# Opening transfers in two halves of x and one whole weight load, and dt's product cut in two

## The chip, the cores and the metric
The kernel runs as one program on all 8 cores of one Trainium2 chip. Its time is the device time of the slowest core in microseconds; the time before is the median of three runs. Durations of single instructions come from one profiled execution, read on its slowest core (core 7) unless another is named.

## The reference, cut to what matters
One layer of a streaming encoder works on 512 tokens of width 1024 in float32. `h = rmsnorm(x)`; `proj = h @ w_in`, whose columns are gates, z, xBC, dt, q, k, v and the pooling input; three mixers (a state-space scan with a short causal convolution on xBC, windowed attention, pooling); each is projected, gated and summed; `x + merged @ w_out`; then a squared-ReLU MLP of width 4096 and a last rmsnorm. The change touches the opening of the first product alone: the columns B of xBC (two tiles of 128 features, b0 and b1), and dt (16 columns). RMSNorm's factor per token is applied to the products' results, so the products start from x times norm1's weight, and the squares of x are summed beside them.

## The kernel before, in words
Each core owns 64 tokens, and computes what it needs of the tokens before them. x lies transposed in SBUF as `x_raw`, 8 tiles (k) of 128 features by 512 tokens. In HBM a partition's 8 tiles lie behind one another, so k tiles in one transfer are rows of k times 2 KB.

**The weights** are one stream of 1 MB loads (`wstream`, rows of 8 KB per partition), issued by SyncE (L414) into a ring of 12 slots and, later, 6 more. A load waits for the slot that it reuses. The stream order is fixed; its last two loads come in parts (L434). Load 0 holds b0's and b1's weights, one half of its row each.

**The opening on SyncE** (L420, L397): the k 0 to 3 parts of load 0 (`load_b(0)`, 512 KB in rows of 2 KB), x's tile 0, tile 1 and tiles 2 to 3, the rest of load 0 (`load_b(1)`), x's tiles 4 to 5, 6 and 7, then the stream. ScalarE's queue issues `vec` (44 KB) and `wdt` (dt's weights, 64 KB, L941); GpSimd's issues small constants.

**Split products.** The first products are made of three float32r products: ScalarE rounds a unit of weights (`hi`, L915, unit 0 and 1 are load 0's halves) and each x tile (`xh`, L954); VectorE makes the remainders (`lo`, L1130; `xl`, L1177); TensorE multiplies hi by xh, hi by xl and lo by xh (L517 to L519). ScalarE squares each x tile (L950), VectorE adds the squares (L1169 to L1173). In the opening TensorE takes one k tile at a time for both b0 and b1 (L552 to L559): 48 matmuls. Until they can start it multiplies a matrix of ones (L549, 34 times, each in the trace as two records). Behind the 48 come the sum of squares against ones (L563, L565), and dt's product of all 8 k (L572).

GpSimd waits for every part of x, copies the own tokens (L450) and issues further constants.

**The rest** runs as one long list on TensorE: keys and values, q, the convolution's features, z, gates, scan, output, and from about 160 us the MLP, whose products read the ring directly (L496, L862) and wait for their loads. The end is the last product's halves added, squared, normalised and stored.

Of the kernel before, what the change touches and what calls it, by code (L numbers as in the profile page):

```python
# [25 lines left out]
P = 128  # L26
# [38 lines left out]


N_CONST = 7
X_PARTS = [(0, 1), (1, 2), (2, 4), (4, 6), (6, 7), (7, 8)]

LAST_PARTS = [(0, 2), (2, 3), (3, 4)]  # L70

# [131 lines left out]
def build(nc, xw, xtok, wstream, wdt, vecs, grps, rows, nfrow, relb, onehot, poolw, eye, later, upto, tokmask, kmask, rcnt,  # L203
          out):
    with ExitStack() as ctx:
# [132 lines left out]
        def sems(*names):  # L338
            return [sem(n) for n in names]
# [4 lines left out]
        acc_free = sems("acc_free0", "acc_free1")  # L344

        x_loaded = [sem(f"x_loaded{n}") for n in range(len(X_PARTS))]
        first_loaded, window_half_used = sems("first_loaded", "window_half_used")
        vec_loaded, wdt_loaded, eye_loaded, const_loaded, rel_loaded, x_kept, bias_loaded, last_loaded, pool_loaded = sems(
            "vec_loaded", "wdt_loaded", "eye_loaded", "const_loaded", "rel_loaded", "x_kept", "bias_loaded", "last_loaded", "pool_loaded")

# [42 lines left out]
        @block.sync  # L393
        def _(sp):
            def load_x(n):
                part = slice(*X_PARTS[n])
                sp.dma_start(x_raw[:, part, :], xw[:, part, :]).then_inc(x_loaded[n], 16)  # L397

            def load_w(n):
                freed = FREED[n]  # L400
                if freed == AFTER_XS5:
                    sp.wait_ge(split_used, UNIT_OF["xs", 5] + 1)
                elif freed == AFTER_ATT:
                    sp.wait_ge(att_o, 1)
                elif freed == AFTER_HALF:
                    sp.wait_ge(window_half_used, 1)
                elif freed == AFTER_ALL:
                    sp.wait_ge(split_used, len(UNITS))
                elif freed in SPLIT_LOADS:
                    sp.wait_ge(lo_ready, max(i for i, u in enumerate(UNITS) if u[0] == freed) + 1)  # L410
                elif freed is not None:
                    sp.wait_ge(light_used, light_count(freed))
                if n < LOADS - 2:
                    sp.dma_start(slot(n), wstream[n]).then_inc(w_loaded[SLOT[n]], 16)  # L414


            def load_b(part, loaded):

                tiles_of = lambda a: a.rearrange("p (b k) -> p b k", b=B_TILES)
                sp.dma_start(tiles_of(ring[:, 0, part * D:(part + 1) * D]), tiles_of(wstream[0])[:, :, part * D // 2:(part + 1) * D // 2])\  # L420
                    .then_inc(loaded, 16)

            load_b(0, first_loaded)
            for n in range(3):
                load_x(n)
            load_b(1, w_loaded[0])
            for n in range(3, len(X_PARTS)):
                load_x(n)
            for n in STREAM[1:]:
                load_w(n)  # L430
            for at, (first, end) in enumerate(LAST_PARTS):
                part = slice(first * PANEL, end * PANEL)
                for n in (LOADS - 2, LOADS - 1):
                    sp.dma_start(slot(n)[:, part], wstream[n, :, part]).then_inc(last_loads[at], 16)  # L434
            sp.wait_ge(out_ready[0], 1)
            sp.wait_ge(out_ready[1], 1)
            sp.dma_start(out[:, 0:PANEL], x3_n[0:OWN, :]).then_inc(out_stored, 16)
            sp.wait_ge(out_stored, 32)
# [33 lines left out]
        def _(pe):  # L472
# [41 lines left out]
            def feature_k(unit, acc, k, column):  # L514

                hi, lo = unit_parts(unit, column, column + P)
                pe.matmul(ps[:, acc % 2, :], hi, xh[:, k, :], start=(k == 0), stop=False)  # L517
                pe.matmul(ps[:, acc % 2, :], hi, xl[:, k, :], start=False, stop=False)  # L518
                return pe.matmul(ps[:, acc % 2, :], lo, xh[:, k, :], start=False, stop=(k == KT - 1))  # L519
# [25 lines left out]


            pe.wait_ge(set_ready, 1)
            for _ in range(34):
                pe.matmul(ps[:, DT_BANK, 0:P], ones[:], ones[:], start=True, stop=True)  # L549


            for k in range(KT):  # L552
                pe.wait_ge(xl_ready, k + 1)
                pe.wait_ge(lo_ready, U_B + k // 4 + 1)
                for b in range(B_TILES):
                    column = (4 * b + k % 4) * P
                    mm = feature_k(U_B + k // 4, b, k, column)
                if k % 4 == 3:
                    mm.then_inc(split_used, 1)  # L559

            pe.wait_ge(sum_ready, 1)
            for column, first in [(c, c * P) for c in range(TOK_TILES)] + [(R_MID0, T - BAND)]:
# [3 lines left out]
                               start=True, stop=True)  # L566
            mm.then_inc(rtok_ps, 1)

            pe.wait_ge(wdt_ready, 1)
            for k in range(KT):  # L570
                j = k % 4 * DT_COLS
                mm = pe.matmul(ps[j:j + DT_COLS, DT_BANK, :], wdt_n[:, k, :], x_raw[:, k, :], start=(k < 4), stop=(k >= 4))  # L572
            mm.then_inc(dt_ps, 1)

            pe.wait_ge(rel_loaded, 64)
            pe.matmul(ps[0:AH, REL_BANK, 0:RELS], relb_sb[0:32, :], onehot_sb[0:32, :], start=True, stop=True)
# [326 lines left out]
        def _(act):  # L903
            own = Order(act, act_own)

            def hi(unit):

                load, half = UNITS[unit]
                if unit == 0:
                    act.wait_ge(first_loaded, 16)  # L910
                else:
                    act.wait_ge(w_loaded[SLOT[load]], times_loaded(load))
                if unit >= SPLITS:
                    act.wait_ge(split_used, unit - SPLITS + 1)
                nc.scalar.copy(w_parts[:, unit % SPLITS, 0, :], slot(load)[:, half * D:(half + 1) * D]).then_inc(hi_ready, 1)  # L915
# [22 lines left out]


            act.dma_start(vec[:], vecs).then_inc(vec_loaded, 16)  # L940
            act.dma_start(wdt_raw[:], wdt).then_inc(wdt_loaded, 16)  # L941
            act.wait_ge(set_ready, 1)
            nc.scalar.activation(std[:, R_ANY:R_ANY + 1], eps[:], ACT.Sqrt)
            hi(0)
            act.wait_ge(vec_loaded, 16)

            def square(k):
                if k >= 4:
                    act.wait_ge(dve_own, k - 3)
                nc.scalar.activation(sq[:, k % 4, :], x_raw[:, k, :], ACT.Square).then_inc(sq_ready, 1)  # L950

            for k in range(KT):
                act.wait_ge(x_loaded[next(n for n, part in enumerate(X_PARTS) if k < part[1])], 16)
                nc.scalar.activation(xh[:, k, :], x_raw[:, k, :], ACT.Identity, scale=vec[:, V_N1 + k:V_N1 + k + 1])\  # L954
                    .then_inc(xh_ready, 1)
                if k >= 1:
                    square(k - 1)
                if k == 3:
                    hi(1)
            square(KT - 1)  # L960
            hi(2)
            hi(3)
# [160 lines left out]
        def _(dve):  # L1123
# [37 lines left out]
            dve.wait_ge(vec_loaded, 16)  # L1161
            dve.wait_ge(wdt_loaded, 16)
            dve.tensor_tensor(wdt_n[:, :, 0:HEADS], wdt_raw[:], spread(vec, V_N1, [[1, KT], [0, HEADS]]), ALU.mult).then_inc(wdt_ready, 1)
            lo(0)

            def add_squares(k):
                dve.wait_ge(sq_ready, k + 1)
# [4 lines left out]
                else:  # L1172
                    dve.tensor_tensor(msum[:], msum[:], sq[:, k % 4, :], ALU.add).then_inc(sum_ready, 1)  # L1173

            for k in range(KT):
                dve.wait_ge(xh_ready, k + 1)
                dve.scalar_tensor_tensor(out=xl[:, k, :], in0=x_raw[:, k, :], scalar=vec[:, V_N1 + k:V_N1 + k + 1],  # L1177
                                         in1=xh[:, k, :].bitcast(F32), op0=ALU.mult, op1=ALU.subtract).then_inc(xl_ready, 1)
                if k >= 1:
                    add_squares(k - 1)  # L1180
                if k == 3:
                    lo(1)
            add_squares(KT - 1)
            lo(2)
            dve.wait_ge(eye_loaded, 16)
# [331 lines left out]
```

## Time and profile before
| what | value |
|---|---|
| median of 3 runs (lowest, highest) | 253.28 us (252.88, 253.64) |
| profiled execution: time, span of core 7 | 252.21 us, 250.2 us |
| spans of cores 0 to 7 | 247.3, 248.5, 245.7, 248.3, 245.2, 248.8, 246.5, 250.2 us |
| TensorE busy, of core 7's span | 229.3 us, 92% |
| bytes moved by DMA, mean rate | 78.06 MB, 312 GB/s |
| ScalarE, VectorE busy | 30%, 41% |

The execution's time is 2.0 us over its span: start and end that the span leaves out. The page's busy shares are means over stages that differ; the 40 slices and the windows show the stages. DMA share is the mean busy share of 16 DMA engines; a value about 1.00 says that packets were under way on all of them, not how fast.

### The profile page before, as it was taken

How to read it: one execution, taken by the hardware profiler on the slowest of the kernel's cores; microseconds unless marked ns; L12 is line 12 of the kernel's file. 1: busy time of each engine (PE TensorE's matmuls, PEld its weight loads, DVE VectorE, ACT ScalarE, POOL GpSimd, SP SyncE). 2: the span in 40 equal slices, each digit the busy share in tenths (PEclk: the TensorE clock that was granted, in tenths of full speed). 3: DMA queues.
4: the chain of work that ended last, by engine and by line, in shares of the span. 5: the costliest groups of instructions: out<-in, count | busy, mean ns of one | idle time of the engine just before them, and what ended most of it. 6: DMA issues, size and time to landing. Idle time of an engine off the chain costs nothing.

```text
span 250.2 us, 3085 instructions; the slowest of 8 cores (245.2 to 250.2 us)
## 1 busy us (share of the span) xinstructions
PE 229.3 (92%) x1234; PEld 130.2 (52%) x1234; DVE 102.2 (41%) x179; ACT 74.4 (30%) x129; POOL 12.8 (5%) x27
## 2 busy tenths in 40 slices
PE   7799999999999999999999999999999998555890
PEld 7776587785573867656754353664332322112330
DVE  0389748699679046770617255212110010010003
ACT  2379344954177226121211064003000000000002
POOL 4005322000000000000000000000000000000000
PEclk9999999999999999999999999999999999999997
DMA  6999999999999999999999999999999999999801
GB/s 115 260 344 341 313 313 318 327 331 346 326 342 344 358 339 343 338 359 326 358 339 296 335 329 350 341 346 344 330 355 337 346 339 348 341 320 345 233 23 42
DMA packets 13278, 78.06 MB, mean 312 GB/s; under 512 B 1968, under 2 KB 2096, under 8 KB 4560
## 3 DMA queue, kind: packets, MB, share of 16 engines
q1 hardware_dynamic: 12144, 76.68, 91.0%
q0 software_dynamic: 752, 0.93, 2.7%
q8 instruction: 10, 0.16, 0.4%
q10 hardware_dynamic: 368, 0.24, 0.3%
q14 instruction: 4, 0.03, 0.0%
HBM read 77.20 MB, written 0.26 MB: 310 GB/s over the span
## 4 chain that ended last, share of the span: by engine, by line
PE 77%; DMA 17%; SPq 2%; DVE 1%; ACT 1%; issue 0%; DVEq 0%
PE ps L496 28%; DMA ring<-wstream 13%; PE ps L517 7%; PE ps L519 7%; PE ps L518 7%; PE ps L862 6%; DMA x_raw<-xw 4%; PE ps L711 3%; PE ps L483 2%; PE ps L484 2%; PE ps L485 2%; SPq L420 2%; PE ps L600 1%; PE ps L700 1%; PE ps L572 1%; PE ps L639 1%
## 5 line engine op out<-in xcount | busy, mean ns | idle before, releaser
L517 PE MATMUL ps<-xh,w_parts 128*128 128x512 f32 x80 | 32.3, 403 | 2.5 <-DVE xl L1177 2.5
L519 PE MATMUL ps<-xh,w_parts 128*128 128x512 f32 x80 | 31.2, 391 | 0.0
L518 PE MATMUL ps<-xl,w_parts 128*128 128x512 f32 x80 | 31.2, 390 | 0.0
L496 PE MATMUL ps<-ring,xn 128*64 128x512 f32 x128 | 29.1, 597 | 0.0
L496 PE MATMUL ps<-ring,h_t 128*64 128x512 f32 x112 | 25.3, 595 | 3.8 <-DMA ring<-wstream 3.8
L862 PE MATMUL ps<-more,hid_t 128*64 128x512 f32 x64 | 22.4, 598 | 3.9 <-DMA ring<-wstream 3.4
L1130 DVE TENSOR_TENSOR w_parts<-ring,w_parts 128x1024 fp32r<-128x1024 f32 x18 | 21.8, 1222 | 9.4 <-ACT w_parts L915 9.3
L1142 DVE SCALAR_TENSOR_TENSOR cacc<-pre,vec,cacc 128x512 f32<-128x512 f32 x30 | 22.5, 751 | 7.2 <-ACT cacc L926 6.5
L862 PE MATMUL ps<-ring,hid_t 128*64 128x512 f32 x64 | 22.1, 597 | 3.0 <-DMA ring<-wstream 3.0
L915 ACT CAST w_parts<-ring 128x1024 fp32r<-128x1024 f32 x18 | 18.7, 1043 | 16.7 <-DMA ring<-wstream 13.1
L1397 DVE TENSOR_SCALAR hid_tok<-ps 128x512 f32<-128x512 f32 x4 | 2.8, 692 | 41.9 <-PE ps L496 41.9
L1108 ACT ACTIVATE hid_t<-ps 128x512 f32<-128x512 f32 x4 | 2.4, 597 | 57.6 <-PE ps L848 57.6
L517 PEld LDWEIGHTS ps<-xh,w_parts 128*128 128x128 f32 x80 | 15.0, 188 | 8.2 <-DVE xl L1177 3.9
L496 PEld LDWEIGHTS ps<-ring,h_t 128*64 128x64 f32 x112 | 8.1, 137 | 19.1 <-issue 19.1
L496 PEld LDWEIGHTS ps<-ring,xn 128*64 128x64 f32 x128 | 8.7, 137 | 16.0 <-issue 15.9
L519 PEld LDWEIGHTS ps<-xh,w_parts 128*128 128x128 f32 x80 | 15.0, 188 | 3.3
L518 PEld LDWEIGHTS ps<-xl,w_parts 128*128 128x128 f32 x80 | 15.0, 188 | 2.8
L1136 DVE TENSOR_TENSOR pre<-ps,rinv 128x512 f32<-128x512 f32 x10 | 6.8, 687 | 21.1 <-PE ps L519 19.8
L862 PEld LDWEIGHTS ps<-more,hid_t 128*64 128x64 f32 x64 | 6.2, 136 | 17.2 <-issue 17.2
L926 ACT ACTIVATE cacc<-pre,vec 128x512 f32<-128x512 f32 x10 | 8.0, 811 | 14.4 <-DVE pre L1136 14.4
L931 ACT ACTIVATE conv<-cacc 128x512 f32<-128x512 f32 x10 | 6.2, 630 | 16.2 <-DVE cacc L1142 16.2
L549 PE MATMUL ps<-ones 128*128 128x128 f32 x68 | 9.7, 313 | 1.4 <-DVE pre L1159 1.4
(254 smaller groups left out, 291.3 us busy)
## 6 DMA issues: line engine op xcount, KB each, us to landing
ring<-wstream SPq DMA_DIRECT2D x54, 1024.0 KB, 25.6
more<-wstream SPq DMA_DIRECT2D x14, 1024.0 KB, 23.1
ring<-wstream SPq DMA_DIRECT2D x4, 512.0 KB, 18.1
x_raw<-xw SPq DMA_DIRECT2D x4, 256.0 KB, 10.0
x_raw<-xw SPq DMA_DIRECT2D x2, 512.0 KB, 10.7
ring<-wstream SPq DMA_DIRECT2D x4, 256.0 KB, 23.2
bias<-relv_sb POOLq DMA_DIRECT2D x8, 48.0 KB, 7.0
poolw_sb<-poolw POOLq DMA_DIRECT2D x1, 256.0 KB, 7.7
```

The lines of the kernel that those rows point to most:

```text
L496: mm = pe.matmul(ps[c * OWN:(c + 1) * OWN, bank, 0:width], x_of(k), slot(load)[:, at:at + width], start=(k == first), stop=(k == last))
L517: pe.matmul(ps[:, acc % 2, :], hi, xh[:, k, :], start=(k == 0), stop=False)
L518: pe.matmul(ps[:, acc % 2, :], hi, xl[:, k, :], start=False, stop=False)
L519: return pe.matmul(ps[:, acc % 2, :], lo, xh[:, k, :], start=False, stop=(k == KT - 1))
L549: pe.matmul(ps[:, DT_BANK, 0:P], ones[:], ones[:], start=True, stop=True)
L711: pe.matmul(ps[:, 4 + g, :], btok[0:rows_n, n % 2, :], xwd[0:rows_n, n % 2, :], start=(c == 0), stop=(c == TOK_TILES - 1)).then_inc(state_ ...
L862: mm = pe.matmul(ps[c * OWN:(c + 1) * OWN, MLP_BANK, :], hid_t[:, n // 2 % 2, block, own_side], slot(load)[:, block * PANEL:(block + 1) * ...
L915: nc.scalar.copy(w_parts[:, unit % SPLITS, 0, :], slot(load)[:, half * D:(half + 1) * D]).then_inc(hi_ready, 1)
L926: nc.scalar.activation(cacc[:, n % 2, :], pre[:, n % 2, HALO:], ACT.Identity, bias=vec[:, V_CB + tile:V_CB + tile + 1], scale=vec[:, V_CW ...
L1130: dve.tensor_tensor(w_parts[:, unit % SPLITS, 1, :], slot(load)[:, half * D:(half + 1) * D], w_parts[:, unit % SPLITS, 0, :].bitcast(F32), ...
L1136: dve.tensor_tensor(pre[:, n % 2, HALO:], ps[:, acc % 2, :], rinv[:], ALU.mult).then_inc(acc_free[acc % 2], 1)
L1142: ins = dve.scalar_tensor_tensor(out=cacc[:, n % 2, :], in0=pre[:, n % 2, tap:tap + T], scalar=vec[:, V_CW + TAPS * tile + tap:V_CW + TAPS ...
```

## The change
The eight opening transfers of x and load 0, and `wdt`'s, become four, all on SyncE's queue: x's tiles 0 to 3 (1 MB, rows of 8 KB), `wdt`, load 0 whole (1 MB, rows of 8 KB), x's tiles 4 to 7. `wdt` leaves ScalarE's queue. The order on the engines follows: ScalarE makes xh of four tiles, one square, hi of units 0 and 1, one square, then the other tiles; VectorE likewise. TensorE multiplies ones 20 times instead of 34 (into another bank), makes dt's product of k 0 to 3, multiplies ones 12 times more, then b0 over k 0 to 3 (first everything with hi, then with lo), b1 the same, then k 4 to 7 as before; dt's product of k 4 to 7 stays behind the sum of squares. The number of matmuls of the 48 and of dt's 8 is unchanged.

```diff
-X_PARTS = [(0, 1), (1, 2), (2, 4), (4, 6), (6, 7), (7, 8)]
+X_PARTS = [(0, 4), (4, 8)]
+HALF_X = KT // 2
...
-            def load_b(part, loaded):
-
-                tiles_of = lambda a: a.rearrange("p (b k) -> p b k", b=B_TILES)
-                sp.dma_start(tiles_of(ring[:, 0, part * D:(part + 1) * D]), tiles_of(wstream[0])[:, :, part * D // 2:(part + 1) * D // 2])\
-                    .then_inc(loaded, 16)
-
-            load_b(0, first_loaded)
-            for n in range(3):
-                load_x(n)
-            load_b(1, w_loaded[0])
-            for n in range(3, len(X_PARTS)):
-                load_x(n)
+            load_x(0)
+            sp.dma_start(wdt_raw[:], wdt).then_inc(wdt_loaded, 16)
+            load_w(0)
+            load_x(1)
             for n in STREAM[1:]:
...
-            for _ in range(34):
-                pe.matmul(ps[:, DT_BANK, 0:P], ones[:], ones[:], start=True, stop=True)
-
-
-            for k in range(KT):
+            def keep_busy(times):
+                for _ in range(times):
+                    pe.matmul(ps[:, RTOK_BANK, 0:P], ones[:], ones[:], start=True, stop=True)
+
+            keep_busy(20)
+
+
+            def dt_part(ks):
+                for k in ks:
+                    j = k % 4 * DT_COLS
+                    mm = pe.matmul(ps[j:j + DT_COLS, DT_BANK, :], wdt_n[:, k, :], x_raw[:, k, :], start=(k < 4), stop=(k >= 4))
+                return mm
+
+            pe.wait_ge(wdt_ready, 1)
+            pe.wait_ge(x_loaded[0], 16)
+            dt_part(range(HALF_X))
+            keep_busy(12)
+
+            for b in range(B_TILES):
+                pe.wait_ge(xl_ready, HALF_X)
+                pe.wait_ge(hi_ready, U_B + b + 1)
+                for k in range(HALF_X):
+                    hi = unit_parts(U_B + b, k * P, (k + 1) * P)[0]
+                    pe.matmul(ps[:, b, :], hi, xh[:, k, :], start=(k == 0), stop=False)
+                    pe.matmul(ps[:, b, :], hi, xl[:, k, :], start=False, stop=False)
+                pe.wait_ge(lo_ready, U_B + b + 1)
+                for k in range(HALF_X):
+                    pe.matmul(ps[:, b, :], unit_parts(U_B + b, k * P, (k + 1) * P)[1], xh[:, k, :], start=False, stop=False)
+            for k in range(HALF_X, KT):
                 pe.wait_ge(xl_ready, k + 1)
-                pe.wait_ge(lo_ready, U_B + k // 4 + 1)
                 for b in range(B_TILES):
-                    column = (4 * b + k % 4) * P
-                    mm = feature_k(U_B + k // 4, b, k, column)
-                if k % 4 == 3:
-                    mm.then_inc(split_used, 1)
+                    mm = feature_k(U_B + b, b, k, k * P)
+                    if k == KT - 1:
+                        mm.then_inc(split_used, 1)
...
-            pe.wait_ge(wdt_ready, 1)
-            for k in range(KT):
-                j = k % 4 * DT_COLS
-                mm = pe.matmul(ps[j:j + DT_COLS, DT_BANK, :], wdt_n[:, k, :], x_raw[:, k, :], start=(k < 4), stop=(k >= 4))
-            mm.then_inc(dt_ps, 1)
+            dt_part(range(HALF_X, KT)).then_inc(dt_ps, 1)
...
-                if unit == 0:
-                    act.wait_ge(first_loaded, 16)
-                else:
-                    act.wait_ge(w_loaded[SLOT[load]], times_loaded(load))
+                act.wait_ge(w_loaded[SLOT[load]], times_loaded(load))
...
-            act.dma_start(wdt_raw[:], wdt).then_inc(wdt_loaded, 16)
...
-            hi(0)
             act.wait_ge(vec_loaded, 16)
+
+            def high_x(k):
+                nc.scalar.activation(xh[:, k, :], x_raw[:, k, :], ACT.Identity, scale=vec[:, V_N1 + k:V_N1 + k + 1])\
+                    .then_inc(xh_ready, 1)
 
             def square(k):
                 if k >= 4:
                     act.wait_ge(dve_own, k - 3)
                 nc.scalar.activation(sq[:, k % 4, :], x_raw[:, k, :], ACT.Square).then_inc(sq_ready, 1)
 
-            for k in range(KT):
-                act.wait_ge(x_loaded[next(n for n, part in enumerate(X_PARTS) if k < part[1])], 16)
-                nc.scalar.activation(xh[:, k, :], x_raw[:, k, :], ACT.Identity, scale=vec[:, V_N1 + k:V_N1 + k + 1])\
-                    .then_inc(xh_ready, 1)
-                if k >= 1:
-                    square(k - 1)
-                if k == 3:
-                    hi(1)
+            act.wait_ge(x_loaded[0], 16)
+            for k in range(HALF_X):
+                high_x(k)
+            square(0)
+            hi(0)
+            hi(1)
+            square(1)
+            act.wait_ge(x_loaded[1], 16)
+            for k in range(HALF_X, KT):
+                high_x(k)
+                square(k - 2)
+            square(KT - 2)
             square(KT - 1)
             hi(2)
...
-            lo(0)
...
+            def low_x(k):
                 dve.wait_ge(xh_ready, k + 1)
                 dve.scalar_tensor_tensor(out=xl[:, k, :], in0=x_raw[:, k, :], scalar=vec[:, V_N1 + k:V_N1 + k + 1],
                                          in1=xh[:, k, :].bitcast(F32), op0=ALU.mult, op1=ALU.subtract).then_inc(xl_ready, 1)
-                if k >= 1:
-                    add_squares(k - 1)
-                if k == 3:
-                    lo(1)
+
+            for k in range(HALF_X):
+                low_x(k)
+            add_squares(0)
+            lo(0)
+            lo(1)
+            add_squares(1)
+            for k in range(HALF_X, KT):
+                low_x(k)
+                add_squares(k - 2)
+            add_squares(KT - 2)
             add_squares(KT - 1)
             lo(2)
```

## Rows read from the trace of the kernel before
**Rows 1.** The page, section 2: DMA busy share in tenths and GB/s, 40 slices.
```profile
DMA  6999999999999999999999999999999999999801
GB/s 115 260 344 341 313 313 318 327 331 346 326 342 344 358 339 343 338 359 326 358 339 296 335 329 350 341 346 344 330 355 337 346 339 348 341 320 345 233 23 42
```

**Rows 2.** Waits of TensorE, core 7: total us, times, longest.
```profile
PE ps L862 <- DMA ring<-wstream: 6.3, 3, 3.0
PE ps L496 <- DMA ring<-wstream: 3.8, 2, 3.1
```

**Rows 3.** The same view of core 5.
```profile
PE ps L862 <- DMA ring<-wstream: 5.1, 2, 3.1
...
PE ps L496 <- DMA ring<-wstream: 0.4, 1, 0.4
```

**Rows 4.** Chain of waits in order of time: start us, us, what.
```profile
6.92 10.79 DMA x_raw<-xw
...
25.11 0.23 PE ps L519
...
26.57 1.85 PE ps L572 x16
...
204.63 31.96 DMA ring<-wstream
...
236.73 7.11 PE ps L862 x32
```

**Rows 5.** Stream issues (L414) from 100 to 240 us, issue to landing.
```profile
DMA to landing us min/median/max: 13.8/22.8/37.5
```

**Rows 6.** Windows, core 7: stretch, busy us by engine, clock, DMA share, GB/s.
```profile
2.00:10.00 8.00, 8.00 (x60) 8.00 (x60) 0.44 (x2) 2.18 (x3) 1.88 (x4) 1.00 0.90 161
10.00:20.00 10.00, 7.45 (x37) 5.86 (x36) 8.24 (x12) 7.45 (x12) 0.81 (x1) 1.00 1.04 362
20.00:40.00 20.00, 20.00 (x121) 14.39 (x121) 14.46 (x21) 11.99 (x18) 8.07 (x16) 1.00 1.01 329
```

**Rows 7.** The same stretches, core 6.
```profile
2.00:10.00 8.00, 8.00 (x59) 8.00 (x59) 2.09 (x3) 3.95 (x6) 1.87 (x4) 1.00 0.91 244
10.00:20.00 10.00, 9.87 (x48) 7.73 (x47) 9.31 (x14) 8.39 (x14) 2.56 (x5) 1.00 1.00 287
20.00:40.00 20.00, 20.00 (x136) 14.32 (x136) 14.13 (x21) 9.62 (x13) 5.93 (x12) 1.00 1.03 330
```

**Rows 8.** The first of them, cores 0 and 1.
```profile
2.00:10.00 8.00, 8.00 (x62) 8.00 (x62) 1.11 (x2) 2.19 (x3) 1.88 (x4) 1.00 0.91 169
...
2.00:10.00 8.00, 8.00 (x53) 8.00 (x53) 1.92 (x3) 2.91 (x4) 1.88 (x4) 1.00 0.85 212
```

**Rows 9.** Timeline of the opening, core 7: start us, us, instruction.
```profile
1.36 9.65 PE L549 MATMUL ps<-ones 128*128 128x128 f32 x68 [1.36 <-DVE pre L1159]
...
8.77 1.05 ACT L915 CAST w_parts<-ring 128x1024 fp32r<-128x1024 f32 x1 [5.62 <-DMA ring<-wstream]
...
11.10 1.35 ACT L954 ACTIVATE xh<-x_raw,vec 128x512 fp32r<-128x512 f32 x2 [1.28 <-DMA x_raw<-xw]
...
19.19 1.12 POOL L450 COPY x_own<-x_raw 128x512 f32<-128x512 f32 x1 [15.31 <-DMA x_raw<-xw]
```

**Rows 10.** Groups by line, 11 to 30 us: count, busy us, mean ns.
```profile
L954 ACT ACTIVATE xh<-x_raw,vec 128x512 fp32r<-128x512 f32 x8 | 5.6, 716 | 2.7 <-DMA x_raw<-xw 2.7
L950 ACT ACTIVATE sq<-x_raw 128x512 f32<-128x512 f32 x8 | 4.8, 616 | 0.0
...
L1177 DVE SCALAR_TENSOR_TENSOR xl<-x_raw,vec,xh 128x512 fp32r<-128x512 f32 x8 | 6.2, 780 | 1.8 <-ACT xh L954 1.7
...
L1171 DVE TENSOR_TENSOR msum<-msum,sq 128x512 f32<-128x512 f32 x6 | 4.1, 684 | 0.0
```

**Rows 11.** Windows of core 1 about its idle stretch.
```profile
16.00:20.00 4.00, 1.90 (x9) 1.16 (x7) 2.81 (x5) 2.10 (x4) 0.21 (x1) 1.00 1.05 346
20.00:24.00 4.00, 4.00 (x11) 3.17 (x12) 3.89 (x6) 4.00 (x8) 3.02 (x5) 0.57 0.98 354
```

More of the change, by code:

```diff
@@ L346, in build @@
         x_loaded = [sem(f"x_loaded{n}") for n in range(len(X_PARTS))]
-        first_loaded, window_half_used = sems("first_loaded", "window_half_used")
+        window_half_used = sem("window_half_used")
         vec_loaded, wdt_loaded, eye_loaded, const_loaded, rel_loaded, x_kept, bias_loaded, last_loaded, pool_loaded = sems(
@@ L1173, in add_squares @@
                     dve.tensor_tensor(msum[:], msum[:], sq[:, k % 4, :], ALU.add).then_inc(sum_ready, 1)
-            for k in range(KT):
+            def low_x(k):
                 dve.wait_ge(xh_ready, k + 1)
```

## The prediction, made before the result was known
> **What bounds the kernel now.** I read the waits first. In the page TensorE is busy for 92% of the span, which looks like the bound. The view of TensorE's waits says otherwise: on core 7 it stands 6.3 and 3.8 us, 10.1 us in all, for loads of the stream [rows 2], and all of that lies in the MLP, behind 200 us. On core 5 it is 5.1 + 0.4 = 5.5 us [rows 3]. So before those waits the end is not TensorE's to set: it has 5.5 to 10.1 us to spare.
>
> The chain of waits confirms it with a trap in it. It shows 31.96 us of a transfer from 204.63 on, ahead of the last 7.11 us of matmuls [rows 4]. The transfer was issued when TensorE freed a slot, so the chain jumps to TensorE there and stays on it back to the opening. But 1 MB does not take 32 us: by the windows the core moves 329 GB/s from 20 to 40 us [rows 6], which is 3.2 us for 1.05 MB. The other 29 us the load stood behind loads issued before it. What sets its landing is how many bytes have gone through since the start. The DMA line of the page is 9 from the second slice to slice 37, and the rate there is 296 to 359 GB/s in every slice from the third on; only the first two show 115 and 260 [rows 1]. The slack of the slots is large too: of the issues after 100 us the closest one landed 13.8 us after it was issued [rows 5]; less 3.2 us of its own, the queue never had under 10.6 us of work before it.
>
> So the kernel is a pipe of 78 MB. A microsecond gained in filling it at the start comes out at the end, unless TensorE runs out of its spare time; and TensorE's own opening comes out nowhere, as long as it moves by less.
>
> **The pipe's first 20 us.** The two cores 6 and 7 move 244 + 161 = 405 GB/s together from 2 to 10 us, 287 + 362 = 649 from 10 to 20, and 330 + 329 = 659 from 20 to 40 [rows 6, 7]. Cores 0 and 1 have 169 + 212 = 381 in the first of these [rows 8]. The DMA share is 0.90 and 0.91 there, so the engines had packets under way and the packets were slow. This is the stretch of rows of 2 KB: load 0's first part and x's first tiles. The Trainium skill says of exactly this (HBM Reference, its opening text on the domain) that the two cores of a pair share the memory's bandwidth, about 358 GB/s each when both stream. The rows agree below it, 649 and 659 for the pair against 716; this is why I count pairs and not core 7 alone.
>
> **The change part by part.**
> Transfers. If 2 to 10 us ran at the later rate, the pair would have (659 - 405) x 8 us = 2.03 MB more, and at 659 GB/s that is 3.1 us of stream. This is the upper end. The lower end is nothing, if the slow stretch is a start that any transfer meets, and less than nothing, if x's wide rows are what is slow (third rival). After the change all of the first 3 MB and everything behind them is in rows of 8 KB, the form of the stretch at 659; half of x's pitch is skipped in each row, which the stream's rows don't have, and something of the start will remain. The value that I take lies nearer to the row at 659 than to the one at 405: three quarters, 2.3 us.
>
> Weighed against it: the Trainium skill (DMA: Bandwidth & Descriptors, Specifications) has transfers at line rate from 512 B up, by which rows of 2 KB are no slower than rows of 8 KB and this term would be 0. The page Perfetto Trace Analysis (DMA Optimizations) says the reverse, that going from 2 KB to 4 or 8 KB can raise throughput much; by it the term would be up to the whole 3.1 us.
>
> `wdt` moved to SyncE's queue: 64 KB, 0.2 us of stream at 329 GB/s, moved in both cases: nothing. SyncE issues four transfers where it issued eight; the stream's first load is issued earlier, but the queue is full anyway: nothing.
>
> TensorE's opening. Landings trail the bytes moved: the first 0.75 MB queued (half of load 0, x's tile 0) was usable at 11.10 us [rows 9], when 8 x 0.161 + 1.1 x 0.362, about 1.7 MB, had gone through [rows 6], some 0.2 MB of them constants (vec 44, wdt 64, eye 64, onehot 32 KB). With 0.75 to 0.8 MB of such lag and 300 GB/s an estimate for x's first half is 2 + 2.05/0.3 = 8.8 us, for load 0 about 12.2, and for the other half 19.2 - 2.3 = 16.9 us (19.19 is where GpSimd's wait for all of x ends [rows 9]). ScalarE: xh 4 x 0.72 to 11.7, a square 0.62, hi(0) 1.05 to about 13.3 [rows 9, 10]. TensorE can then run its 48 matmuls; before, those behind each other in the chain stood 0.23 us apart [rows 4], 11.0 us: to 24.3. VectorE's last xl comes at 16.9 + 0.72 + 0.78 to 18.4 and then 3 x (0.78 + 0.68) later, 22.8, in time for the last six. Before, the 48 ended at 25.3. Half of dt's 1.85 us [rows 4] has moved ahead, where TensorE waits for load 0: another 0.9 us. Sum about 2.0 us early. If nothing of the start recovers, x's first half lands near 12, load 0 near 15.4, hi(0) is ready at 16.5; 24 matmuls (5.5), then four k of 1.4 us, since the last half of x still lands at 19.2: 27.5, less 0.9, which is 1.2 us late. Both are inside the 5.5 to 10.1 us to spare, so I cost it at nothing; the cover is the wait for the stream in the MLP.
>
> Idle TensorE. 20 multiplications of ones instead of 34: before they ran to 11.0 us [rows 9], now to about 7, and TensorE stands until dt's half. On core 1 a pause ahead of 20 us (busy 1.90 of 4 us) was followed by a granted clock of 0.57 on the mean of the next 4 us: the level of 1.2 GHz for most of it, 11 matmul records in 4.0 us of busy time where there had been 9 in 1.9 us [rows 11]. Price at most some 2 us of TensorE, covered in the same way.
>
> **Sum.** Against the profiled execution (252.21 us, span 250.2 and 2.0 around it): 252.2 - 2.3 = 249.9. The median of the runs is 1.07 us above that execution, so the forecast in terms of the median is 253.3 - 2.3 = 251.0 us.
>
> **The rivals.**
> 1. A cold start. The slow stretch comes from all 8 cores beginning at once, whatever the rows. For it: from 10 to 20 us rows of 2 and 4 KB were still in flight, and the pair moved 649 GB/s, within 2% of the later rate. Against it: nothing is left to be cold after the first two or three us, yet it lasts to about 10. Time: 253.3, within 0.5.
> 2. TensorE sets the end after all, as the chain of waits reads at first sight. Then the opening's shift counts and not the stream's: 2.0 us early gives 251.3, 1.2 us late 254.5. For it: the chain stays on TensorE for most of the span. Against it: 5.5 to 10.1 us of waits for data, and the 32 us of [rows 4].
> 3. Slower: x's rows are slow because of their pitch. Each row of x lies 16 KB behind the last one; with 8 KB of it read at once 16 engines walk over the same places of the memory. Suppose both x halves go at the 200 GB/s per core that the pair has in the first stretch (405/2), and load 0 at 329: 2 + 5.2 + 3.2 + 5.2, and 0.7 for the constants, 16.3 us for 3.37 MB. Before, the average core of the pair had 8 x 0.2025 + 6.3 x 0.3245 = 3.66 MB by 16.3 us. The deficit of 0.29 MB is 0.9 us: 254.2. It decides as soon as x goes below 221 GB/s: 3.37 MB were reached at 15.4 us before, which leaves 2 x 4.75 us for x. For it: all of the slow stretch has x's rows or load 0's 2 KB pieces in it; against it: x's tiles from 10 to 20 us were also at that pitch.
>
> **How the numbers follow.** The forecast with a gain of 1.2 to 3.4 us: 0.56. Rival 1: 0.20. Rival 3: 0.14. Rival 2: 0.10, half of it early. About 0.3%, 0.76 us, is what a measurement can tell here. Faster: 0.56, 0.05 of rival 2, 0.05 of rival 1's edge, 0.66. Same: 0.15 of rival 1, 0.02 of rival 2, 0.01 of rival 3, 0.18. Slower: 0.13 of rival 3, 0.03 of rival 2, 0.16. The low end of the range is the full 3.1 us and half a microsecond, for a start that runs above the steady rate as 10 to 20 us did on core 7 (362 against 329 [rows 6]): 249.7. The high end takes in rival 1 and most of rival 3: 254.2. The forecast's own range is 249.9 to 252.1.
>
> **What would show it.** The windows: the pair's 2 to 10 us at 550 GB/s or more, where 400 means rival 1, and a stretch about 10 to 16 us below 450 means rival 3. The stream's last landing, before 236.6 us, now 2 to 3 us earlier with the same 7 to 9 us behind it. TensorE's waits for loads in the MLP: fewer by the gain in the stream if its opening has not moved, 10.1 - 2.3 + 2.0, about 10 us on core 7, if it is 2 us early. If those waits are gone, or the opening's shift and the end's agree where the rates don't, rival 2 was right. The forecast is wrong if the first slices' rates are as before, or if they are higher and the later ones lower, so that the bytes at 40 us are the same.

## The result, and the profile after

The changed kernel takes 249.43 us (median of 5 runs, 249.04 to 250.22); the kernel before, measured further beside it, has a median of 252.88 us. The ratio is 0.9867, 95% interval 0.9833 to 0.9900: 3.4 us, 2.5 to 4.2. Two later repetitions, on two chips, gave 0.9899 (0.9864 to 0.9934) and 0.9892 (0.9833 to 0.9950), about 2.5 and 2.7 us. In some executions of any of these kernels a part of the cores runs at a lower granted clock and the time is longer; the ratios leave these out. The forecast of 251.0 had the sign and the cause of the gain, but 249.43 lies 0.3 us under the low end of its range.

The profiled execution took 249.04 us; its slowest core is core 0 with 247.3 us. The spans of the eight cores are 244.9 to 247.3 us, where they were 245.2 to 250.2. I read cores 6 and 7 here, to set them beside [rows 6] and [rows 7]. The windows first (stretch, busy us by engine, granted clock, DMA share, GB/s), core 6 and then core 7:

```profile
2.00:10.00 8.00, 7.87 (x50) 6.84 (x50) 1.58 (x3) 2.71 (x6) 1.87 (x4) 1.00 0.91 275
10.00:20.00 10.00, 9.51 (x54) 8.17 (x53) 8.13 (x12) 7.84 (x13) 2.72 (x5) 1.00 1.00 317
20.00:40.00 20.00, 20.00 (x129) 15.01 (x129) 17.13 (x25) 11.21 (x17) 5.65 (x11) 1.00 1.01 326
...
2.00:10.00 8.00, 6.67 (x39) 6.48 (x38) 0.00 (x0) 2.41 (x5) 1.88 (x4) 1.00 0.92 249
10.00:20.00 10.00, 9.27 (x55) 7.34 (x56) 8.46 (x13) 6.95 (x12) 2.96 (x5) 1.00 1.00 314
20.00:40.00 20.00, 20.00 (x120) 15.29 (x120) 16.98 (x24) 12.31 (x18) 5.85 (x12) 1.00 1.00 336
```

From 2 to 10 us the pair moves 275 + 249 = 524 GB/s, where it was 405; the other three pairs 530, 529 and 527. The prediction's sign for this stretch was 550 or more, with 400 for a cold start: it came out between the two, nearer to the first. From 10 to 20 it is 631, a little less than 649, and from 20 to 40 it is 662 against 659. The page's two lines of core 0, DMA share and GB/s in 40 slices, answer to [rows 1]:

```profile
DMA  6999999999999999999999999999999999999921
GB/s 160 278 305 346 340 305 338 321 334 321 338 351 330 337 341 342 345 331 338 334 349 342 331 319 332 341 335 327 345 341 342 346 343 346 330 346 337 292 108 42
```

The first two slices are 160 and 278 where they were 115 and 260; the long middle is as it was. The chain of waits of core 7 (start us, us, what) answers to [rows 4]:

```profile
25.84 1.01 PE ps L578 x10
...
27.06 0.99 PE ps L551 x8
...
199.98 33.35 DMA ring<-wstream
233.47 7.11 PE ps L873 x32
```

The last matmuls begin at 233.47, where it was 236.73: 3.3 us earlier with the same 7.11 us. But the 48 matmuls of b0 and b1 end at 25.84, 0.5 us later than before, and dt's product at 28.05, 0.4 us earlier. On core 7 TensorE's opening has hardly moved, the end has. Its timeline (start us, us, instruction):

```profile
1.36 7.31 PE L543 MATMUL ps<-ones 128*128 128x128 f32 x40 [1.36 <-DVE pre L1173]
...
8.26 2.56 ACT L954 ACTIVATE xh<-x_raw,vec 128x512 fp32r<-128x512 f32 x4 [5.58 <-DMA vec<-vecs]
...
10.53 1.06 PE L551 MATMUL ps<-x_raw,wdt_n 128*32 128x512 f32 x8 [1.85 <-DVE wdt_n L1177]
...
13.48 2.00 ACT L923 CAST w_parts<-ring 128x1024 fp32r<-128x1024 f32 x2 [2.14 <-DMA ring<-wstream]
...
14.67 0.47 PE L564 MATMUL ps<-xh,w_parts 128*128 128x512 f32 x1 [0.20 <-ACT w_parts L923]
```

x's first half is usable at 8.26 us, load 0 at 13.48. TensorE's waits for loads in the MLP on core 7, 10.1 us in [rows 2]:

```profile
PE ps L873 <- DMA ring<-wstream: 4.4, 3, 2.4
PE ps L489 <- DMA ring<-wstream: 2.1, 1, 2.1
```

They are 6.5 us: the stream is 3.3 us ahead and TensorE level, and 10.1 - 3.3 is about that. Core 7 was the slowest before, though, and shows more than the others: over the eight cores the mean span fell by 1.3 us between these two traces (247.6 to 246.3), and the waits for loads of the ring from 7.5 to 7.2 us on the mean.

### The profile page after: what moved, and what is told of

Read it like the earlier page. It is cut to its first block, busy times and chain, and to the rows that moved or that the text cites. A ratio compares the mean times of both kernels' runs of the same rounds, so it can differ in the third digit from the quotient of the medians.

```text
span 247.3 us, 3065 instructions; the slowest of 8 cores (244.9 to 247.3 us)
## 1 busy us (share of the span) xinstructions
PE 229.1 (93%) x1230; PEld 130.8 (53%) x1230; DVE 101.7 (41%) x179; ACT 74.3 (30%) x129; POOL 12.3 (5%) x27
## 4 chain that ended last, share of the span: by engine, by line
PE 78%; DMA 18%; ACT 1%; DVE 1%; SPq 0%; issue 0%; DVEq 0%
PE ps L489 28%; DMA ring<-wstream 18%; PE ps L510 7%; PE ps L512 7%; PE ps L511 7%; PE ps L873 6%; PE ps L722 3%; PE ps L476 2%; PE ps L478 2%; PE ps L477 2%; PE ps L611 1%; PE ps L711 1%; PE ps L564 1%; PE ps L565 1%; PE ps L568 1%; PE ps L650 1%
## 5 line engine op out<-in xcount | busy, mean ns | idle before, releaser
L510 PE MATMUL ps<-xh,w_parts 128*128 128x512 f32 x72 | 28.8, 400 | 0.0
L512 PE MATMUL ps<-xh,w_parts 128*128 128x512 f32 x72 | 28.1, 390 | 0.0
L511 PE MATMUL ps<-xl,w_parts 128*128 128x512 f32 x72 | 28.1, 390 | 0.0
L510 PEld LDWEIGHTS ps<-xh,w_parts 128*128 128x128 f32 x72 | 13.5, 188 | 4.2 <-issue 1.6
L512 PEld LDWEIGHTS ps<-xh,w_parts 128*128 128x128 f32 x72 | 13.5, 188 | 2.9
L511 PEld LDWEIGHTS ps<-xl,w_parts 128*128 128x128 f32 x72 | 13.5, 188 | 2.6
L543 PE MATMUL ps<-ones 128*128 128x128 f32 x64 | 10.2, 333 | 1.4 <-DVE pre L1173 1.4
```

The lines of the kernel that those rows point to most:

```text
L543: pe.matmul(ps[:, RTOK_BANK, 0:P], ones[:], ones[:], start=True, stop=True)
```

## The experiments

Ratios are to the kernel before, measured beside each kernel on the same chip. The chips and the times of measuring differ: its median was 255.88, 251.93, 252.14 and 251.53 us in four sets of runs, on three chips. "Mean span" is the mean over the eight cores, averaged over the runs.

**1. All rows back to 2 KB** (`rows_2k`).

```diff
-                sp.dma_start(x_raw[:, part, :], xw[:, part, :]).then_inc(x_loaded[n], 16)
+                for k in range(first, end):
+                    sp.dma_start(x_raw[:, k, :], xw[:, k, :]).then_inc(x_loaded[n], 16)
...
-            load_w(0)
+            for j in range(4):
+                part = slice(j * PANEL, (j + 1) * PANEL)
+                sp.dma_start(slot(0)[:, part], wstream[0, :, part]).then_inc(pieces_loaded if j < 3 else w_loaded[0], 16)
```

> The changed kernel with its order of transfers and of work, but x's halves and load 0 each cut into four transfers with rows of 2 KB. Theory (row size): the pair's rate from 2 to 10 us falls from 525-530 GB/s back to about 400, and the time goes back most of the way, to 252 or more against 249.4. Rival (order of transfers, or fewer queues in use at the start): the rate stays above 500 and the time stays at 249.4 within 0.8.

Ratio 1.0040 (0.9996 to 1.0084). The pairs move 379, 384, 398 and 413 GB/s from 2 to 10 us; cores 6 and 7:

```profile
2.00:10.00 8.00, 8.00 (x50) 7.04 (x50) 1.73 (x4) 2.97 (x6) 1.88 (x4) 1.00 0.95 198
10.00:20.00 10.00, 8.00 (x47) 6.89 (x47) 6.96 (x10) 7.05 (x12) 3.09 (x5) 1.00 1.05 363
20.00:40.00 20.00, 20.00 (x120) 15.24 (x120) 17.15 (x26) 11.65 (x17) 5.16 (x11) 1.00 0.99 282
...
2.00:10.00 8.00, 6.98 (x39) 6.78 (x38) 0.00 (x0) 0.84 (x3) 1.88 (x4) 1.00 0.89 215
10.00:20.00 10.00, 8.75 (x54) 7.06 (x55) 6.75 (x10) 6.78 (x11) 1.22 (x3) 1.00 0.99 273
20.00:40.00 20.00, 19.71 (x111) 14.68 (x109) 17.11 (x26) 13.54 (x20) 7.15 (x14) 1.00 1.01 333
```

The order of transfers and of work is the changed kernel's, the rows are narrow, and all of the gain is gone. Rival 1 of the prediction, a cold start that any transfer meets, falls for the part of the slow stretch that went away.

Two things stay open. The edit makes 13 transfers of 4, twelve of them of 256 KB, so narrow rows and small transfers are not told apart; no run has the one without the other. And the loss, 3.6 to 4.4 us against the changed kernel's ratios, is more than the first stretch accounts for. Its pairs have 394 GB/s on the mean from 2 to 10 us, where the three kernels with whole transfers measured beside it (`no_dt_fill`, `pe_late`, `extra_load`) have 510: 0.93 MB, 1.4 us. From 20 to 40 us, where the stream's rows are 8 KB again, they have 611 to 635, those three 642 to 665: another 0.6 MB, 1.0 us. Why that stretch is slower no run shows.

**2. Which rows** (`x_rows_2k` and `w_rows_2k`: either half of the edit above).

> The changed kernel with only x's halves in rows of 2 KB (four transfers each, at 16 KB pitch), load 0 whole. Theory (row size, wherever it is): the pair's rate from 2 to 10 us, in which mostly x moves, falls from 525 GB/s to about 400 to 430, and most of the gain is lost, ratio 0.995 to 1.003. Rival (it was load 0's pieces that were slow): the rate and the ratio stay at 0.987 to 0.99.

> The changed kernel with only load 0 in rows of 2 KB (four transfers at 8 KB pitch), x's halves whole. Theory: 2 to 10 us keep 500 GB/s or more for the pair, 10 to 20 us lose a little, since load 0 now moves there; a loss of 0 to 1 us, ratio 0.987 to 0.992. Rival (load 0's pieces were the slow ones): 0.995 or more.

With narrow x the ratio is 0.9952 (0.9920 to 0.9984), with a narrow load 0 it is 0.9936 (0.9911 to 0.9961); the changed kernel beside them had 0.9899. With narrow x, cores 4 and 5 have from 2 to 10 us:

```profile
2.00:10.00 8.00, 6.58 (x47) 5.80 (x46) 1.02 (x3) 2.15 (x5) 1.89 (x4) 1.00 0.97 276
...
2.00:10.00 8.00, 5.56 (x39) 5.37 (x38) 0.00 (x0) 0.67 (x2) 1.88 (x4) 1.00 0.91 198
```

With a narrow load 0 the same two cores have, from 2 to 6 us (x's wide rows) and from 6 to 10 us:

```profile
2.00:6.00 4.00, 4.00 (x20) 4.00 (x20) 0.00 (x0) 0.68 (x2) 1.89 (x4) 1.00 0.84 210
6.00:10.00 4.00, 3.06 (x28) 2.26 (x27) 0.95 (x2) 1.41 (x3) 0.00 (x0) 1.00 0.99 321
...
2.00:6.00 4.00, 4.00 (x23) 4.00 (x23) 0.00 (x0) 0.68 (x2) 1.88 (x4) 1.00 0.88 264
6.00:10.00 4.00, 3.46 (x31) 2.43 (x30) 1.58 (x3) 2.05 (x4) 0.00 (x0) 1.00 0.89 107
```

Core 5 drops to 107 GB/s in the second stretch, at a DMA share of 0.89. In that run cores 1, 3, 5 and 7 had 127, 118, 107 and 136 there, their partners 261 to 321. Both kinds of narrow rows cost: x's 0.0053 of the ratio (1.3 us), load 0's 0.0037 (0.9 us). The ratios' intervals overlap the changed kernel's; the mean spans show the cost more clearly, 246.3 us in both against 245.4. I missed both rates from 2 to 10 us. With narrow x it is 474 to 493 GB/s per pair, not 400 to 430. With a narrow load 0 it is 443 to 458, not 500 or more, and from 10 to 20 us 662 to 690, not a little less than the changed kernel's 642 to 657; the ratio of 0.9936 lies outside the expected 0.987 to 0.992 too. Only where all of the opening is narrow does the rate fall to 400.

**3. More bytes** (`extra_load`): one 1 MB load more behind x's second half.

```diff
             load_x(1)
+            sp.dma_start(slot(STREAM[11]), wstream[STREAM[11]]).then_inc(extra_loaded, 16)
             for n in STREAM[1:]:
+                if n == STREAM[11]:
+                    sp.wait_ge(extra_loaded, 16)
```

> The changed kernel with one more load of 1 MB (the twelfth load's bytes, read twice) behind x's second half, so that the opening's own transfers are untouched. Theory (the stream sets the end): all later landings are 3.2 us later and the time is 249.4 + 3.2 = 252.6. Rival (TensorE's chain or free slots set the end): the extra bytes are absorbed and the time stays at 249.4 within 0.8.

Ratio 1.0015 (0.9985 to 1.0046). Against the changed kernel's 0.987 to 0.990 that is 0.012 to 0.015 more, 3.0 to 3.8 us, for 3.2 expected. The changed kernel itself did not run on this chip; against `pe_late` of experiment 4, measured beside it, the time is 3.1 us longer. The chain of waits of core 6 ends as it always does, later:

```profile
206.28 34.45 DMA ring<-wstream
240.86 7.11 PE ps L877 x32
```

The stream sets the end, and 1 MB costs what its bytes take.

**4. TensorE later, without dt's filling** (`no_dt_fill`, `no_dt_fill_2`; in `pe_late`, instead, 20 more multiplications of ones).

```diff
-            keep_busy(20)
+            keep_busy(34)
...
-            dt_part(range(HALF_X))
-            keep_busy(12)
...
-            dt_part(range(HALF_X, KT)).then_inc(dt_ps, 1)
+            pe.wait_ge(wdt_ready, 1)
+            dt_part(range(KT)).then_inc(dt_ps, 1)
```

> The changed kernel's transfers, but dt's product whole behind the sum of squares again and 34 multiplications of ones at the start, as before. Theory (the stream sets the end): TensorE's opening ends 0.9 to 1 us later, its waits for loads in the MLP shrink by as much, and the time stays at 249.4 within 0.5. Rival (TensorE's chain sets the end): 250.3 or more.

> The changed kernel's transfers with dt's product whole at its old place and 34 multiplications of ones, a second time, since the first left the ratio unclear. In its trace TensorE stood 3 to 4 us before the product of b0 and b1, its granted clock then fell to the lower level for some 3.4 us, and the opening ended 2 to 3 us later than in the changed kernel. Theory (the stream sets the end as long as the slots' margin is not used up): ratio within 0.003 of the changed kernel's 0.988. Rival (TensorE's opening counts in full): 0.996 or more.

The first of the two gave no ratio, since only one of its four runs counts; the second gave 0.9870 (0.9830 to 0.9910), the changed kernel's. So dt's first half in the wait is worth nothing at the end that an interval of 1 us either way could show. Its multiplications do keep the clock up. In the second run TensorE stands 1.4 to 3.6 us before the first product, and on five of the eight cores the granted clock falls behind that pause; on cores 0, 5 and 7 (2.1, 2.9 and 1.4 us) it stays at 1.00. Core 1 stood 2.0 us:

```profile
10.00:14.00 4.00, 2.15 (x20) 1.96 (x18) 2.41 (x5) 2.65 (x5) 0.00 (x0) 1.00 1.03 319
14.00:18.00 4.00, 3.80 (x10) 3.01 (x11) 3.58 (x4) 2.98 (x6) 1.32 (x2) 0.57 0.98 311
```

Its granted clock is 0.57 on the mean from 14 to 18 us (the level of 1.2 GHz for most of it). In the three traces of the changed kernel it is 1.00 from 10 to 20 us on every core. Over the eight cores the 48 matmuls end at 25.9 us in this run, where they end at 24.85 in the changed kernel on the same chip: 1.1 us later, at no cost.

> The changed kernel with 20 more multiplications of ones (4.9 us) behind dt's first half, which make TensorE's product of b0 and b1 begin 3.5 to 4 us later. Theory (the stream sets the end, TensorE has 5 to 9 us of waits to spare): these waits shrink by about 4 us and the time stays within 0.8 of 249.4. Rival: 253 or more.

`pe_late` gave 0.9880 (0.9819 to 0.9941). The first product began at 17.55 us on core 4 and 18.35 on core 2, where the changed kernel's cores have 12.8 to 14.7: 3 us or more late. The 48 matmuls end at 28.5 us on the mean, 3.7 us after the changed kernel's 24.85. The cost is small, but the interval leaves room for up to 1.5 us.

**5. The transfers in another order** (`load_first`).

```diff
+            load_w(0)
             load_x(0)
             sp.dma_start(wdt_raw[:], wdt).then_inc(wdt_loaded, 16)
-            load_w(0)
             load_x(1)
```

> The changed kernel with load 0 (contiguous) ahead of x's first half (which skips half of every 16 KB) in the queue. It tells what holds the pair at 525 GB/s from 2 to 10 us instead of 660. Theory (x's pitch): the rate from 2 to 6 us rises above that of the changed kernel's, by which the first 20 us gain up to 0.3 MB per core. Rival (a start that any transfer meets): the rate of each stretch stays within 5%, and so does the time, ratio 0.987.

Both expectations missed the time: the ratio is 1.0038 (1.0002 to 1.0075), slower than before. The rates of the opening are the changed kernel's: 535, 535, 536 and 529 GB/s per pair from 2 to 10 us, with contiguous rows first. That clears x's pitch, and with it the prediction's third rival. What is lost is lost later. TensorE now waits for `wdt` and x, core 2 (total us, times, longest):

```profile
PE ps L551 <- DVE wdt_n L1177: 5.8, 1, 5.8
```

and here are core 2 from 2 to 6 and from 100 to 140 us, and core 3 from 2 to 6:

```profile
2.00:6.00 4.00, 4.00 (x21) 4.00 (x20) 0.00 (x0) 0.67 (x2) 1.88 (x4) 1.00 0.87 240
100.00:120.00 20.00, 20.00 (x99) 12.26 (x97) 13.66 (x23) 6.59 (x12) 0.00 (x0) 1.00 0.87 286
120.00:130.00 10.00, 10.00 (x47) 7.73 (x46) 3.25 (x5) 1.77 (x3) 0.00 (x0) 1.00 1.02 307
130.00:140.00 10.00, 10.00 (x42) 5.17 (x42) 4.12 (x7) 2.22 (x6) 0.00 (x0) 1.00 0.86 306
...
2.00:6.00 4.00, 4.00 (x28) 4.00 (x28) 0.00 (x0) 0.67 (x2) 1.88 (x4) 1.00 0.95 286
```

The DMA share falls to 0.87 and 0.86, for the first time outside the opening and the tail. I read this as the queue of issued loads running thin, which experiment 6 tests. The 48 matmuls end at 30.0 us on the mean of the cores, 5.1 us later than in the changed kernel, and the mean span is 3.1 us longer (248.5 against 245.4).

**6. TensorE much later, transfers untouched** (`pe_8_late`).

```diff
-            keep_busy(12)
+            keep_busy(12 + 40)
```

> The changed kernel with 40 more multiplications of ones (9.8 us) behind dt's first half: TensorE's product of b0 and b1 begins about 9 us later, and nothing in the transfers of the first 20 us changes. The kernel with load 0 first lost all of the gain (ratio 1.004) with as many bytes at 100 us as the changed one. Theory (slots): TensorE frees slots later, the queue of issued loads runs thin between 100 and 160 us, the DMA share falls under 0.97 there and the time rises by 4 us or more, ratio 1.003 or more. Rival (the order of the first transfers hurt by itself): the DMA share stays at 1.00, and the time rises only by what TensorE's waits in the MLP can't cover, at most 9 - 5.5 = 3.5 us, ratio under 1.002.

Ratio 1.0156 (1.0107 to 1.0205), and 6.6 us more mean span than the changed kernel on the same chip (252.0 against 245.4). The 48 matmuls end at 32.5 us on the mean, 7.6 us late. Core 5, and below the windows the stream's issues from 90 to 160 us (issue to landing):

```profile
2.00:10.00 8.00, 6.34 (x47) 5.56 (x46) 1.09 (x3) 2.37 (x5) 1.88 (x4) 1.00 0.93 255
10.00:20.00 10.00, 10.00 (x91) 9.75 (x88) 8.05 (x12) 7.70 (x13) 2.79 (x5) 1.00 0.98 321
20.00:100.00 80.00, 80.00 (x423) 56.16 (x422) 50.54 (x91) 36.56 (x65) 6.24 (x12) 1.00 1.00 333
100.00:160.00 60.00, 59.76 (x313) 34.24 (x313) 30.50 (x48) 17.91 (x33) 0.51 (x1) 1.00 0.93 305
...
DMA to landing us min/median/max: 6.9/11.5/18.2
```

The same stretch and the same view of `after_again`, core 5:

```profile
100.00:160.00 60.00, 59.76 (x337) 32.65 (x337) 29.65 (x51) 15.08 (x28) 0.51 (x1) 1.00 1.00 337
...
DMA to landing us min/median/max: 11.5/16.5/20.8
```

32 GB/s less over 60 us are 1.9 MB, 5.7 us of stream. The opening's rates are the changed kernel's. A load that lands 6.9 us after its issue, of which 3.1 us are its own bytes, has little before it in the queue. That the 16 engines don't run out together, so that the share sinks before the queue is empty, is my reading; no view shows it. The theory of the slots holds, its rival (at most 3.5 us) does not.

**7. The small constants later** (`const_late`: GpSimd waits for x's first half before its first transfer).

> The changed kernel with GpSimd's five first constants (eye 64 KB, onehot 32 KB and three small ones, in rows of 512 B or less) issued only when x's first half has landed. Theory (small rows beside the large ones are what still holds the pair at 525 GB/s from 2 to 10 us): that stretch rises to 570 or more and the time falls by 0.5 to 1 us, ratio 0.984 to 0.986. Rival (a start that any transfer meets): rates and time as in the changed kernel, ratio 0.988 to 0.990.

Ratio 0.9880 (0.9833 to 0.9926), 528 to 538 GB/s per pair from 2 to 10 us. Nothing changed; what still holds that stretch under 660 are not these rows. The other kernels here that open with rows of 8 KB alone had 496 to 539 there. What sets that value stays open.

**8. Both kernels again, and both traced on one chip** (`after_again`; `before_again`, `after_third`).

> The changed kernel once more, for the spans of all cores over many runs. The change's own result was a ratio of 0.9867 to the kernel before, while its spans averaged over the 8 cores fell by only 1.3 us in the profiled executions. Theory (two parts: more bytes early, and cores that end closer together): the mean span falls by 1.3 to 2 us and the slowest core's lead over the mean by another 0.5 to 1.2 us; ratio 0.985 to 0.990. Rival (bytes alone, the rest was one uneven execution of the kernel before): mean and slowest fall alike, by 1.3 to 2 us, ratio 0.992 to 0.995.

> The kernel before, unchanged, traced again on the chip on which the changed one is traced too. On another chip the spans averaged over the cores fell by 2.05 us with the change, while the bytes moved by 20 us in single traces were only 0.42 to 0.47 MB per core more, 1.3 us. Theory (all of it is bytes of the opening, and the first trace of the kernel before was a good one): here the lead of the changed kernel at 20 us is 0.6 MB per core or more. Rival (something later adds to it): the lead at 20 us is again 0.4 to 0.5 MB, and grows behind it.

> The changed kernel traced on the same chip as before_again. Ratio 0.985 to 0.991 by all earlier runs; the mean of the spans lower by 1.5 to 2.5 us.

Beside `after_again` the mean span falls from 247.5 (30 runs) to 245.4 us (12 runs), the slowest core from 249.75 to 247.25: 2.05 and 2.5 us. Beside `after_third` it is 247.5 (21 runs) to 245.4 (4 runs), and 249.6 to 246.95: 2.1 and 2.6 us. `before_again` against the same kernel gave 1.0016 (0.9981 to 1.0051). Cores 4 and 5 of `before_again`:

```profile
2.00:10.00 8.00, 8.00 (x62) 8.00 (x62) 0.93 (x2) 2.18 (x3) 1.89 (x4) 1.00 0.91 169
10.00:20.00 10.00, 8.18 (x38) 6.11 (x36) 8.66 (x12) 8.40 (x14) 1.79 (x4) 1.00 1.04 369
20.00:40.00 20.00, 19.84 (x124) 14.38 (x124) 14.54 (x22) 11.07 (x16) 6.62 (x13) 1.00 1.00 324
...
2.00:10.00 8.00, 8.00 (x53) 8.00 (x53) 1.84 (x3) 3.77 (x6) 1.88 (x4) 1.00 0.89 240
10.00:20.00 10.00, 10.00 (x53) 8.07 (x51) 8.88 (x13) 8.42 (x15) 1.95 (x4) 1.00 1.00 286
20.00:40.00 20.00, 19.84 (x131) 14.30 (x132) 15.09 (x22) 10.17 (x14) 6.59 (x13) 1.00 1.00 341
```

and of `after_third`:

```profile
2.00:10.00 8.00, 6.29 (x47) 5.60 (x46) 1.00 (x3) 2.62 (x6) 1.89 (x4) 1.00 0.89 252
10.00:20.00 10.00, 8.77 (x52) 7.32 (x49) 7.71 (x11) 7.01 (x12) 3.22 (x5) 1.00 0.98 318
20.00:40.00 20.00, 20.00 (x122) 15.23 (x122) 16.97 (x25) 12.05 (x18) 5.71 (x12) 1.00 1.00 340
...
2.00:10.00 8.00, 8.00 (x49) 7.04 (x49) 1.60 (x4) 3.46 (x7) 1.88 (x4) 1.00 0.91 281
10.00:20.00 10.00, 9.45 (x54) 8.13 (x54) 8.37 (x12) 8.07 (x14) 3.27 (x5) 1.00 1.00 329
20.00:40.00 20.00, 20.00 (x112) 14.87 (x112) 15.66 (x23) 10.04 (x14) 5.65 (x11) 0.91 1.00 329
```

Over the four pairs the means are 400, 655 and 655 GB/s before and 535, 641 and 670 after. That is 8 x 135 = 1.08 MB more per pair, 10 x 14 = 0.14 MB less, 20 x 15 = 0.30 MB more: 1.24 MB ahead at 40 us, at 670 GB/s 1.8 us of stream. That is most of the 2.1 us of mean span. The other two traces of the changed kernel are 1.0 MB ahead at 40 us, 1.5 us of stream, and from 40 to 160 us none of the three is faster than before (669 to 674 GB/s per pair on the mean, against 675 to 676). So 0.3 to 0.6 us of the mean is not accounted for. The expectation of 0.6 MB per core at 20 us was too high (0.94 MB per pair, 0.47 per core), and the other part, a growth behind it, was 0.15 MB per core up to 40 us. The last 0.5 us of the slowest core's 2.6 is that the cores end closer together. Neither comparison alone tells these 0.5 us from nothing. Over all 61 runs of the kernel before and the 28 of four runs with the changed transfers (`after_again`, `after_third`, `const_late`, `no_dt_fill_2`) the slowest core's lead over the mean is 2.25 against 1.80 us, 0.45 less, with an interval of 0.3 either way.

## Why the prediction missed, step by step

**What bounds the kernel** was right in the main: experiment 3 adds nothing but bytes and gets their price. The chain of waits, which stays on TensorE for most of the span, misleads as the prediction said.

**The stream's term** had the right cause in the form of the opening's transfers, shown by experiment 1 (rows and transfer size together), and was mis-sized in two directions. I took three quarters of the way from 405 to 659 GB/s in 2 to 10 us, 595; it came to 524 to 539 in two traces and 502 to 536 in the third, about half, which is worth 1.6 us and not 2.3. What I left out was behind it: 20 to 40 us gained 15 GB/s per pair in the traces of one chip, where 10 to 20 us lost 14. By bytes the sum is 1.5 to 1.8 us; the mean span fell by 2.1.

**The step that failed** is the one from pairs to the time, the sum 253.3 - 2.3. I counted the mean of a pair and called it the kernel's gain, and so put the change of the spread between the cores at nothing, without a reason. The time is that of the slowest core, and before the change it lay 2.1 to 2.3 us over the mean, after it 1.6 to 1.8. The 2 to 10 us windows of [rows 6 to 8] showed cores at 161 and 169 beside partners at 244 and 212, and I read this as a reason to average, not as a spread that wide rows might lessen (after: 246 to 281 on all cores). That the uneven opening causes the uneven end is argued, not shown. For it: in both traces of the kernel before, the core with the fewest bytes from 2 to 10 us ends last (core 7 with 161 GB/s at 250.2 us, core 3 with 136 at 250.0). Against it: at 20 us that core 7 had 4.9 MB, the middle of the eight (4.6 to 5.2); `w_rows_2k`, with 107 beside 321, has a lead of 1.5 us only; and `load_first`, with 250 to 283 GB/s on every core, one of 2.4.

With the spread the gain is 2.5 to 2.6 us on two chips and 3.4 (2.5 to 4.2) in the first comparison. Taken from 253.28, the gain on the two chips gives 250.7, inside the range; so of the 1.6 us between 251.0 and 249.43 about 0.5 is the spread, 0.4 the median before, and the rest is what the first comparison has above the later two, within its interval. The range's low end allowed 3.6 us from a median of 253.28, and that median of three runs itself went to 252.88 with five. I had allowed nothing for it; a range on a time has to.

**Landings.** x's first half was estimated at 8.8 us, measured at 8.26; load 0 at 12.2, measured at 13.48. hi(0) came 1.2 us later than worked out, and TensorE's opening was not 2.0 us early but level. It cost nothing, as stated.

**TensorE's spare time** was sized wrongly. I took 5.5 to 10.1 us from its waits in the MLP and 10.6 us from the closest landing [rows 5]. `pe_8_late` is 7.6 us late and loses 6.6, `load_first` 5.1 late and loses 3.1, `pe_late` 3.7 late and loses between nothing and 1.5, `no_dt_fill_2` 1.1 late and loses nothing. So the spare time of the changed kernel is some 1 to 3 us, and where the loss is large the DMA share and the rate are down between 100 and 160 us, long before TensorE's first wait for a load. The closest landing misleads like the waits do: on core 5 it was 11.5 us in the changed kernel, 8.4 without the load's own 3.1, and a delay of 7.6 us was paid almost in full. The prediction's sum didn't need more, so the forecast survived this error; the `load_first` order, on which I expected no loss, did not.

**The clock.** That TensorE's pause would bring the clock down did not happen in the changed kernel: dt's half and the 12 multiplications fill it, and all eight cores show 1.00 from 10 to 20 us. Without them it did happen, on five cores of eight.

**The two pages** weighed in the prediction. The Trainium skill has transfers at line rate from 512 B up (DMA: Bandwidth & Descriptors, Specifications), which would have made the stream's term 0; here rows of 2 KB in transfers of 256 KB moved 379 to 413 GB/s per pair and rows of 8 KB in transfers of 1 MB 496 to 539, in the same stretch and order. The Trainium skill's Perfetto Trace Analysis (DMA Optimizations) says that batching small transfers, of 2 KB into 4 or 8 KB, can raise throughput much. The runs agree, with the limit that from 10 to 20 us `rows_2k` moved 636 to 649 and the changed kernel 631 to 657.

## What to carry to other kernels

In a kernel whose DMA engines are busy from the start to the end, the first microseconds of the stream are as dear as any others: look at GB/s per pair of cores in the first windows, and give the opening the same form of transfer (1 MB, wide rows) as the rest. Before moving work behind a longer transfer, ask how much later an engine may start without thinning the queue of loads in the middle of the kernel. Here neither its waits for data at the end (5.5 to 10.1 us) nor the closest landing said it; delaying the engine in steps and watching the DMA share and GB/s of that stretch did. And for a kernel timed by its slowest core, work out the gain for the mean and say separately what happens to the spread.

## What the runs showed of the hardware

Narrow rows cost most in the opening. From 2 to 10 us the kernel before and `rows_2k` ran at 368 to 427 GB/s per pair, but from 10 to 20 us the kernel before moved 649 to 669 with rows of 2, 4 and 8 KB in its transfers, mostly more than the changed one's 631 to 657 with 8 KB alone. Whether it is the first microseconds or the transfers then under way that make the difference, no run tells. I had not expected the DMA share to say so little: from 2 to 10 us it is 0.82 to 0.95 before and 0.88 to 0.97 after.

The stretch can also be uneven between the two cores of a pair: 161 and 244 before, 321 and 107 in `w_rows_2k`. Narrow rows alone don't do it. With all of the opening narrow, in `rows_2k`, every core has 186 to 215 from 2 to 10 us, and the pairs split only from 10 to 20 (273 to 288 beside 357 to 363). The trace has nothing that says which core is favoured.
